# Loading the small inputs and the rows of x behind the forget units, and filling scan's first values by a copy of 8 columns

### What is the reference?

```python
def _hgrn2(h, w_in, lb, norm_w, w_o):
    proj = h @ w_in
    q, f, i, g = jnp.split(proj, [H * DK, 2 * H * DK, 2 * H * DK + H * DV], axis=-1)
    q = jax.nn.silu(q)
    fg = lb + (1.0 - lb) * jax.nn.sigmoid(f)
    k = 1.0 - fg
    b = jnp.cumsum(chunk(jnp.log(fg)), axis=3)     # inside chunks of 32 tokens
    qd = qc * jnp.exp(b)
    kd = kc * jnp.exp(-b)
    kl = kc * jnp.exp(b_last - b)
    ...
# behind it: h = layernorm(ALPHA * h + mix), the PEER mixer, shared K/V from h,
# then the attention layer with sinks and rotary tables from `positions`
```

### Which lines change?

The tile `mask_first` goes away. GpSimd issues only the load of `lb` at the start, which has a semaphore of its own now; the four other small inputs and the two loads of the rows of x are issued once TensorE has finished the four forget units. VectorE clears `first` once, and then copies into it the first column of each of the 8 chunks, where it multiplied all 256 columns of `f` with a mask. VectorE waits for the four small inputs ahead of the rotary angles.

```diff
         def _(pool):
             own = Chain(pool, pool_own)
-            for dst, src in ((B.lb_t, lb), (B.pos_i, positions), (sink_t, sinks), (norm_t, norm_w),
-                             (first_t, first_key)):
-                pool.dma_start(dst[:], src).then_inc(small_in, 16)
-            pool.dma_start(h_a[:], x_a).then_inc(rows_in, 16)
-            pool.dma_start(h_b[:], x_b).then_inc(rows_in, 16)
+            pool.dma_start(B.lb_t[:], lb).then_inc(lb_in, 16)
...
-            own(pool.memset(B.mask_first[:], 1.0))
-            own(pool.affine_select(out=B.mask_first[:], in_=B.mask_first[:], compare_op=ALU.is_equal,
-                                   fill=0.0, base=0, pattern=[[1, CHUNK]], channel_multiplier=0))
             for k in range(HALF):
                 own(pool.memset(B.freq[:, k:k + 1], float(np.float32(THETA) ** np.float32(-2 * k / ROPE))))
             pool.engine_nop().then_inc(consts, 1)
+
+
+            pool.wait_ge(unit_done, U_Q)
+            for dst, src in ((B.pos_i, positions), (sink_t, sinks), (norm_t, norm_w), (first_t, first_key)):
+                pool.dma_start(dst[:], src).then_inc(small_in, 16)
+            pool.dma_start(h_a[:], x_a).then_inc(rows_in, 16)
+            pool.dma_start(h_b[:], x_b).then_inc(rows_in, 16)
...
-            dve.wait_ge(small_in, 16 * 5)
+            dve.wait_ge(lb_in, 16)
...
             own(dve.tensor_tensor(B.lb_f[:], B.lb_t[:, 0, :], B.lb_m[:], ALU.mult))
+            own(dve.memset(B.first[:], 0.0))
             split_lo(dve, 0)
             split_lo(dve, 1)
...
-                    own(dve.tensor_tensor(chunks(B.first[:]), chunks(f),
-                                          B.mask_first[:].unsqueeze(1).broadcast_to([P, NCH, CHUNK]), ALU.mult))
+                    own(dve.tensor_copy(chunks(B.first[:])[:, :, 0:1], chunks(f)[:, :, 0:1]))
                     own(dve.tensor_tensor_scan(dec, f, B.first[:], 0.0, ALU.mult, ALU.max))
...
+            dve.wait_ge(small_in, 16 * 4)
             own(dve.tensor_copy(B.pos_f[:], B.pos_i[:]))
```

More of the change, by code:

```diff
@@ L176, in build @@
              ("past", [P, HEADS], F32), ("first", [P, SEQ], F32), ("tmp", [P, SEQ], F32),
-             ("mask_att", [P, P], I32), ("mask_first", [P, CHUNK], F32), ("lb_t", [P, 2, HEADS], F32),
+             ("mask_att", [P, P], I32), ("lb_t", [P, 2, HEADS], F32),
              ("lb_m", [P, HEADS], F32), ("lb_f", [P, HEADS], F32), ("lb_1", [P, HEADS], F32),
@@ L227, in build @@
         decays, kl_turned, kl_read = sem("decays"), sem("kl_turned"), sem("kl_read")
+        lb_in = sem("lb_in")
         att_raw, att_ready, past_sum, past_set, delta, state_ready = (
```

### What did one profiled run look like?

One profiled execution on the slowest core, in us unless ns is written; L12 is line 12 of the kernel. 1 busy time (PEld: TensorE's weight loads), 2 busy tenths in 40 slices (PEclk: granted clock), 3 DMA queues, 4 the chain that ended last, 5 costly groups with the idle time before them and its releaser, 6 DMA issues.

```text
span 885.1 us, 7698 instructions; the slowest of 8 cores (859.6 to 885.1 us)
## 1 busy us (share of the span) xinstructions
PE 590.0 (67%) x2634; PEld 315.2 (36%) x2634; DVE 503.0 (57%) x1324; ACT 98.7 (11%) x215; POOL 373.4 (42%) x415
## 2 busy tenths in 40 slices
PE   4999998649999877786666756765326467213234
PEld 3997965625555434332222322221003133100000
DVE  1799434839653675647674577644745321664344
ACT  1331221020100010000100001000100121110000
POOL 3000000425566555656564665565654100266550
PEclk9999997757788899989897999787558567755555
DMA  8997346768899999999999999999998998199994
GB/s 224 348 336 248 123 144 191 192 237 279 299 324 328 328 331 327 316 323 333 325 320 326 299 337 319 332 325 332 319 329 326 321 337 320 51 320 331 318 341 163
DMA packets 64614, 257.17 MB, mean 291 GB/s; under 512 B 7312, under 2 KB 7456, under 8 KB 58560
## 3 DMA queue, kind: packets, MB, share of 16 engines
q0 software_dynamic: 55648, 202.02, 69.2%
q1 hardware_dynamic: 8928, 54.66, 18.5%
HBM read 256.52 MB, written 0.13 MB: 290 GB/s over the span
## 4 chain that ended last, share of the span: by engine, by line
DMA 33%; PE 30%; DVE 12%; POOL 11%; issue 9%; another core or an unknown queue 3%; ACT 2%; SPq 1%; POOLq 0%; DVEq 0%
DMA u_rows<-u_dram,expert 19%; DMA v_rows<-v_dram,expert 12%; PE ps L716 11%; POOL u_rows L373 6%; POOL v_rows L373 5%; PE ps L418 3%; PE ps L431 3%; PE ps L665 2%; DMA raw<-stream_dram 2%; DVE tmp L1064 2%; DVE u_rows L1319 2%; PE ps L483 1%; PE ps L720 1%; PE ps L612 1%
## 5 line engine op out<-in xcount | busy, mean ns | idle before, releaser
L1319 DVE SCALAR_TENSOR_TENSOR u_rows<-u_rows,ps 128x1024 f32<-128x1024 f32 x192 | 232.7, 1220 | 227.8 <-DMA u_rows<-u_dram,expert 166.6
L716 PE MATMUL ps<-v_rows,weight 128*128 128x512 f32 x512 | 283.9, 710 | 98.8 <-DVE weight L1332 50.1
L373 POOL DMA_INDIRECT u_rows<-u_dram,expert x192 | 182.4, 950 | 226.2 <-DVE expert L1296 152.5
L373 POOL DMA_INDIRECT v_rows<-v_dram,expert x192 | 181.5, 945 | 190.1 <-PE ps L716 91.0
L716 PEld LDWEIGHTS ps<-v_rows,weight 128*128 128x128 f32 x512 | 111.1, 226 | 264.5 <-issue 176.5
L720 PE MATMUL ps<-v_rows,weight 128*32 128x256 f32 x512 | 63.5, 602 | 135.5 <-DVE weight L1332 80.2
L720 PEld LDWEIGHTS ps<-v_rows,weight 128*32 128x32 f32 x512 | 14.1, 137 | 184.2 <-DMA v_rows<-v_dram,expert 108.9
L939 ACT ACTIVATE gelu<-dot 128x2 f32<-128x2 f32 x96 | 19.3, 203 | 476.3 <-DVE u_rows L1319 343.9
L418 PE MATMUL ps<-xT_t,raw 128*128 128x160 f32 (+1 forms) x288 | 42.9, 309 | 0.0
L418 PEld LDWEIGHTS ps<-xT_t,raw 128*128 128x128 f32 x288 | 41.1, 190 | 1.2 <-issue 0.2
L1332 DVE TENSOR_SCALAR weight<-ident,gelu,gate 128x128 f32<-128x128 f32 x128 | 39.7, 361 | 1.8 <-ACT gelu L939 1.8
(11 more groups left out here) (283 smaller groups left out, 581.8 us busy)
## 6 DMA issues: line engine op xcount, KB each, us to landing
raw<-stream_dram SPq DMA_DIRECT2D x45, 1024.0 KB, 16.9
u_rows<-u_dram,expert POOLq DMA_INDIRECT x192
v_rows<-v_dram,expert POOLq DMA_INDIRECT x192
ln_par<-ln_dram SPq DMA_DIRECT2D x4, 512.0 KB, 11.7
keys_t<-keys_dram SPq DMA_DIRECT2D x2, 1024.0 KB, 16.2
xT_t<-xT_dram SPq DMA_DIRECT2D x4, 256.0 KB, 8.3
raw<-stream_dram SPq DMA_DIRECT2D x2, 512.0 KB, 10.5
ln_par_b<-ln_b_dram SPq DMA_DIRECT2D x4, 256.0 KB, 13.6
```

Of the source, the lines that this page charges most:

```text
L373: pool.indirect_dma_start(to[:, n % ROWS, :], None, table, bass.IndirectOffsetOnAxis(ap=B.expert[:, u, k:k + 1], axis=0)).then_inc(arrived ...
L716: last = pe.matmul(acc[:, f], B.weight[:, n % ROWS, :], row[:, f], start=first, stop=end, skip_group_check=True)
L1319: dve.scalar_tensor_tensor(r, r, 1.0, h, ALU.mult, ALU.mult, accum_out=B.dot[:, u, k:k + 1]).then_inc(dots, 1)
```

### How fast was the old version?

| | us |
|---|---|
| median of 3 runs | 889.97 |
| lowest and highest run | 884.56, 894.86 |
| the profiled execution, its own time | 886.79 |
| its span on core 7, the slowest core | 885.1 |
| spans of the eight cores | 859.6 to 885.1 |
| mean granted TensorE clock, by core | 0.773 to 0.821 |

### What was expected?

The prediction took TensorE's row of products in the first 75 us, waiting for weights and VectorE's low halves, as the bound. Terms of 2.0 + 2.2 = 4.2 us off 890 gave 886.0 us, within 878.5 to 892.5.

### Did it help?

Run time went down by 0.74%.

| | before | changed |
|---|---|---|
| median of 20 runs, us | 890.43 | 884.36 |
| lowest and highest | 884.56, 899.36 | 880.62, 889.18 |
| the profiled execution, its own time | 886.79 | 885.84 |
| span of its slowest core | 885.1 (core 7) | 884.1 (core 1) |

The ratio to before is 0.9926, with a 95% interval of 0.9908 to 0.9944: 6.6 us gained of 890.4 (5.0 to 8.2). The two profiled executions differ by less than 1 us, so the gain cannot be read from their spans. It has to be looked for at marks inside them, as the mean of the eight cores.

What follows compares the result with a forecast made beforehand.

Steps and rivals of the forecast that it cites:

- The early traffic: First 28 us: without 0.67 MB on GpSimd's queue, what stands behind lands up to 2.6 us earlier; 2.0 us counted.
- The copy: VectorE's first 75 us: eight 256-column products of 0.43 us become 8-column operations of 0.16 us, saving 2.2 us.
- How much TensorE could use: TensorE's waits for VectorE's low halves, 2.8 us, limit the usable copy gain, so all 2.2 us count.
- the first unit: Start of TensorE: it waited 10.3 us for the first weight unit; an earlier one moves its whole row of products.
- The late loads: Issued near 40 us, wanted only after 75 us: their 2.6 us of DMA time should stop nobody.
- The sum: Whole kernel: 2.0 + 2.2 = 4.2 us of 890 gained, if the gather stages behind simply shift.
- A range of 14 us: Whole kernel's time: 886.0 us predicted, within 878.5 to 892.5.
- 0.82 for "within 1%": Whole kernel: chance 0.82 of a change within 1%, against 0.12 faster and 0.06 slower by over 1%.
- The other side: Gathers and the slowest core's clock fall differently; time ends like before's upper run or above, about 898 us.

### Why was the prediction right, and what it left out?

Three marks are used in this part: the start of `f` (VectorE begins its work on the forget gates), the last low half (VectorE has split the last value unit) and the first gather on GpSimd. The main cause of the 6.6 us is shown in two parts, both on one path in the first 75 us. First, 0.66 MB of rows of x no longer share the DMA engines with xT and the first weight units, and VectorE's forget work starts 2.5 us earlier (29.46 and 29.77 us in two traces before, 27.04 after, mean of the cores). Second, the stretch from the start of `f` to the last low half, which holds the forget work of eight heads, is 1.95 us shorter (44.96 to 43.01), since a copy of 8 columns (0.17 us) stands where a product of 256 columns took 0.43 us. Together 4.5 us. The rest of the kernel only shifts, as closely as single traces can tell: from the first gather to the end the mean core took 717.4 to 720.6 us in six of the seven traces that can be compared, whatever was done at the start, and 713.5 in the first trace of before. That one trace's lucky end is why the two profiled spans differ by 1 us while the medians differ by 6: its mean core took 875.8 us, where the 42 other executions of before that count in the ratios had 877.1 to 887.1.

Point by point:

- **The early traffic, forecast as 2.0 of a possible 2.6 us.** Measured 2.5 us. Without the rows of x, SyncE's queue moved 0.69 MB more in the first 20 us. With the two loads of the rows of x alone put back to the start, the start of f went back from 27.04 to 29.54 us; with the rows loaded twice it went up to 32.37. So nearly all of the 2.6 us that 0.67 MB take at 253 GB/s reached the path, and the small inputs had no part that shows. The term was 0.5 us too small. The Trainium skill, in "DMA: Bandwidth & Descriptors", section "Queues, rings and completion order", says that each DMA engine takes turns between the queues that have work for it. By that, a load on GpSimd's queue slows SyncE's stream from the moment it is issued; the traces agree, with 4.26 MB against 4.95.
- **The copy, forecast as 8 x 0.27 = 2.2 us.** Measured 1.95 us: the copy took 0.17 to 0.18 us, not the 0.16 of a contiguous operation on 8 columns, and the stretch that holds it went from 44.96 to 43.01 us. The Trainium skill, in "VectorE: DVE Perf Modes", the section on the TRN2 errata, states a measured fixed term of about 150 cycles for an operation at 0.96 GHz. An estimate from that page is 0.16 us plus 8 columns, and the trace is near it.
- **How much TensorE could use, forecast by its 2.8 us of waiting for low halves.** The argument was that the copy can gain no more than TensorE had waited for VectorE. The sum held, but the argument did not. As the mean of the cores this wait fell only from 3.6 to 2.9 us (on core 7 it rose from 2.8 to 3.1), while VectorE's last low half came 4.4 us earlier: TensorE came to its value products 2.9 us earlier as well (53.6 against 56.5 us), so its wait was not used up. What bounds the stretch is VectorE: from the start of f to the last low half it works without a gap (no pause above 0.04 us before, 0.08 after), and whatever shortens this row, or starts it earlier, moves the end one to one. For the same reason it was unit F3 (the last of the forget gates), not the first unit, as the forecast had it, whose landing mattered: the chain of waits runs through F3's split.
- **The late loads, forecast to stop nobody.** Right. Moved back by another 40 us they changed neither mark by more than 0.1 us.
- **The sum, 4.2 us, against 6.6 (5.0 to 8.2).** The marks give 4.5 us, just below the interval. A further 0.37 us is sure: the stretch from the last low half to the end of the first normalization of the 128 earlier rows never took less than 64.76 us with the product and 64.40 with the copy, in each of eight traces. It arises at one wait, of VectorE's first product of the turned heads with their gates (before on core 4, and the copy alone on core 5):

```profile
117.52 0.22 DVE L1177 TENSOR_TENSOR oT<-ps,gT 128x64 f32<-128x64 f32 x1 [1.44 <-PE ps L593]
114.21 0.23 DVE L1174 TENSOR_TENSOR oT<-ps,gT 128x64 f32<-128x64 f32 x1 [1.07 <-PE ps L597]
```

With the product it starts right behind the last of TensorE's ten transposes, with the copy right behind the sixth, on 62 of the 64 cores, though the program's wait at this place is the same. Why is open. Above this floor the stretch is longer on some cores, mostly by one to three steps of 1.6 us; there the granted clock had fallen. It was above the floor on 14 of 28 cores with the product and on 9 of 32 with the copy, with means of 66.45 (standard error 0.4) and 65.17 us (0.2). Taken at face value this makes 1.3 us, the 0.37 among them, and the sum 5.8 us, inside the interval. But it is eight traces, and the clock may have fallen where it did by chance, so this part is likely and not shown.
- **A range of 14 us and 0.82 for "within 1%".** The time lay in the range and the change within 1%. The other side (a slowest core that falls differently, 898 us) did not come; 20 runs against 20 shrink such luck to 1.6 us, where the three runs of before spread over 10.

The times of the two parts alone (4.5 us for the moved loads, 4.7 for the copy) add up to more than the whole. Their intervals are 2.5 us wide to either side and share the same runs of before, so nothing should be built on this excess. It goes mostly with taking the slowest core: by the mean of the eight cores over the same executions the moved loads gain 3.2 us (1.5 to 4.9) and the copy 2.4 (0.9 to 3.8), 5.6 together, and the changed kernel's mean core took 875.3 us against 881.3 in the 42 executions of before, 5.9 less, though these were not timed side by side. So the parts add up, to about 1 us more than the 4.5 of the marks, which leaves room for the 0.37 us and for part of the clock's share, and shows neither by itself. The marks in the traces, where the stretch on VectorE repeats within 0.1 us and the mean start of f within 0.3 us, size the parts far better than the timed runs do.

### What carries over to other kernels?

At the start, when the first work waits for its weights, a byte that is issued early and used late can cost its full share of the DMA time: 0.66 MB cost 2.5 us here, and cost nothing at 37 or 79 us. Ask of each early load when it is first read. Where a row of small VectorE operations sits between a landing and TensorE's next input, count its operations at their fixed price: a gain there can come through in full even in a kernel of 890 us, if the stages behind only shift. And read such a gain at marks inside the trace, as a mean over the cores; the spans of two single executions hid it.

### What did the runs show of the hardware that was not expected?

Two cores of a pair start unequally. Busy times, granted clock (PEclk) and bandwidth from 10 to 15 us and from 50 to 60 us, changed kernel, core 0 and then core 1:

```profile
core 0: us, PE busy (x) PEld busy (x) DVE busy (x) ACT busy (x) POOL busy (x), PEclk, DMA share, GB/s
10.00:15.00 5.00, 4.18 (x12) 3.05 (x10) 2.71 (x10) 1.31 (x3) 0.00 (x0) 1.00 0.95 220
50.00:60.00 10.00, 8.27 (x51) 7.46 (x51) 9.67 (x12) 2.67 (x3) 0.00 (x0) 1.00 0.98 331
```

```profile
core 1: us, PE busy (x) PEld busy (x) DVE busy (x) ACT busy (x) POOL busy (x), PEclk, DMA share, GB/s
10.00:15.00 5.00, 5.00 (x17) 4.10 (x16) 2.72 (x10) 1.14 (x3) 0.00 (x0) 1.00 1.03 362
50.00:60.00 10.00, 10.00 (x54) 8.69 (x54) 9.64 (x12) 2.69 (x3) 0.00 (x0) 1.00 0.99 336
```

At 50 us both have about 333 GB/s; at 10 us one has 220 and the other 362. It is so in all four pairs (0 and 1, 2 and 3, and so on) of this trace: cores 0, 2, 5 and 6 had 207 to 228 GB/s and started f at 28.5 to 29.3 us, cores 1, 3, 4 and 7 had 362 to 387 and started it at 24.9 to 25.8. Which core of a pair is ahead changes from trace to trace: with the rows of x loaded at 79 us it was core 2, not 3. The sum of a pair was 582 to 596 GB/s in these 5 us. The Trainium skill, in "HBM Reference", section "Specifications (TRN2)", says that the two cores of a pair share the bandwidth of one memory domain. No run here shows that this is the cause of the unequal start: at 50 to 60 us the same pairs had 665 to 678 GB/s together, so at 10 us a pair was below what it reached later, and still one core had far more than the other. A difference of 4 us between cores is larger than either part of this change, which is one more reason to take means.

TensorE's clock at the start: with the rows of x loaded early, 3 to 5 of the 8 cores of each of five traces show a granted clock below 1.00 in the first 30 us; in both traces of the changed order (rows at 37 and at 79 us, both with the copy) none does, and with the loads moved alone two do (0.96, falling at 24 us). On core 2 of the kernel before the mean was 0.83: the granted clock was at 1.2 GHz from 14.1 to 24.3 us and at 2.4 around it. TensorE had idled up to 7.2 us and from 10.9 to 12.9 us before it fell; a third idle time, of 3.25 us, came behind the fall, from 16.4 to 19.6 us. Its first 30 us before (same columns):

```profile
0.00:30.00 30.00, 17.26 (x53) 13.18 (x54) 5.92 (x11) 7.52 (x8) 8.33 (x30) 0.83 0.85 248
```

and changed, where TensorE idled up to 7.2 us and from 13.6 to 15.6 us:

```profile
0.00:30.00 30.00, 20.17 (x93) 16.64 (x94) 9.11 (x15) 10.21 (x11) 4.28 (x22) 1.00 0.91 261
```

Since VectorE bounds the stretch that follows, this gives no time of its own here.

A like difference is seen where TensorE reaches the first of the value units' low halves. With the product of 256 columns it waited there 2.3 to 3.4 us as the mean of a trace, with the copy 0.9 to 1.7. From 55 to 70 us the granted clock was below 1.00 on 17 of 28 cores with the product and on 4 of 32 with the copy (both figures without the four cores left out above). A shorter row on VectorE thus goes with a steadier clock on TensorE; that it brings time behind the last low half is the part above that is likely and not shown.
